# Three changes together: an odd-frequency transform at the front, expert rows gathered by lower and higher expert, and column norms with a reworked router chain

## The chip, the core and the metric

The kernel runs on one core of a Trainium2 chip. The time is the device time of one execution in microseconds. In the rows PE is TensorE, PEld its weight loads, DVE VectorE, ACT ScalarE, POOL GpSimd and SP the sync engine; "q" behind an engine means its sequencer, which issues DMAs. Only the order that semaphores force holds between engines; each engine runs its own instructions in the order in which they are written.

## The reference

The program is one inference step of two layers on 128 prompt and 256 sample tokens, 1024 features, all in float32. What matters here, cut:

```python
h = rmsnorm(x, norm_g[l, 0]) * (1 + sc1) + sh1      # sh, sc, g: six rows of silu(cond) @ ada_w[l] + ada_b[l]
out = even_mixer(h) if l % 2 == 0 else odd_mixer(h)  # attention + Hyena, or a recurrent block
x = x + g1 * out
h = rmsnorm(x, norm_g[l, 1]) * (1 + sc2) + sh2
x = x + g2 * moe(h, router_w, router_b, moe_w_gate[l], moe_w_up[l], moe_w_down[l])

def moe(h, ...):                                     # 16 experts in 4 groups, two experts per token
    scores = sigmoid(h @ router_w); sel = scores + router_b
    best = argmax(sum of the two largest sel of each group)
    idx = top_k(sel inside the best group, 2); w = scores[idx] / sum(scores[idx])
    return sum over the two experts of w * (silu(h @ w_gate) * (h @ w_up)) @ w_down

def bidir_long_conv(u, h_fwd, h_bwd, d):             # Hyena: rfft of length 2L, product, irfft
    return causal_fft_conv(u, h_fwd) + flip(causal_fft_conv(flip(u), h_bwd)) + u * d
```

## The kernel before

Tokens lie in three chunks of 128 (chunk 0 prompt, 1 and 2 sample). All five engines have programs written out by hand; there is no scheduler. The stages in order:

**Front.** PE needs the Hyena filters: a small sine network (L562, with DVE and ACT between its layers), 12 matrix products (`filters`, L537), DVE's decay and the sums and differences of forward and backward filters (L1295 to 1301), then `spectra` (L545), which multiplies them with tables of cosines and sines. Frequency 0 and the last one share a row of the table, so four further products with a single output row keep the last frequency's value (`c0`), and a row is zeroed and mended later (L418, L1623). Between these, `ada0` multiplies 24 pieces of 1 MB of layer 0's modulation weights, through a ring of four buffers that SP refills when PE has used one (L289). Filters wait for `filt_ld`, three transfers that ACT issues behind its first wait (L1005 to 1007).

**Input projection** (L796), with the last ten `ada0` pieces between its first five tiles; then Hyena with its two transforms (L833, DVE's products L1603), attention with the pieces of `ada1` between, and the output projection. DVE's `gated` adds the result to `x` (L1376).

**Norm and router.** `norm` (L1338) scales each chunk by its 1/rms and applies scale and shift rows in two passes over 1024 columns. PE transposes (L612), ACT and DVE copy to `hT`, and `router` (L590) takes `hT` as the stationary side and 16 router columns as the moving side, 24 products. DVE's `router` (L1391) is a chain of small drained steps that finds the two experts, with 48 values per row. PE then sums the choices over tokens with nine products (L640), DVE makes slots and counts (L1438 to 1451) and, behind the branch on the counts, the one-hot matrices `place` (L1492).

**Experts.** Six `gather` products sets (L691) sort the rows of `h` into expert order. SP streams 6 MB of weights per expert into two sets of buffers (`experts`, L307): an expert's buffers are refilled when PE or ACT says that it is used. Per expert, PE does `gate_up`, two transposes and `down`; an expert with over 64 rows takes two halves. ACT copies the result to `y_h`, and POOL stores it to a DRAM table `y_rows` with two DMAs (L463, L467). After the last store POOL fetches, for each chunk, each token's two rows with indirect DMAs (L473); ACT scales the first by its gate (L1146) and DVE adds the second, multiplies by the `g2` row and adds to `x` (L1579, L1456, L1458), 1024 columns each.

Layer 1 has the recurrent block in place of attention and Hyena, and the same norm, router and expert stages.

## Time and profile before

| | |
|---|---|
| median of three runs | 1224.53 us (1223.38 to 1227.7) |
| the profiled execution | 1224.34 us, span 1222.7 us |
| busy: PE, PEld, DVE, ACT, POOL | 86%, 47%, 29%, 19%, 10% |
| granted clock of TensorE, mean | 0.928 of full |
| DMA read from HBM | 304.5 MB, 262 GB/s over the span |
| the chain that ended last | PE 63%, DMA 14%, DVE 8%, SP's sequencer 5%, ACT 4% |

A share of busy time is a mean over stages with different limits. What a stage loses is read from the waits of the engine that is followed next in the chain: PE in the front, DVE and PE by turns in the router, the weight stream with PE in the experts, POOL and then DVE behind them.

### The profile page before, as it was taken

The page shows a single profiled execution, that of the slowest core. Times are in us where ns is not written, and L with a number is a line of the kernel's source. Part 1 is how long each engine was busy: PE and PEld are TensorE (multiplying, and loading weights), DVE is VectorE, ACT ScalarE, POOL GpSimd, SP SyncE. Part 2 cuts the span into 40 slices and gives each one's busy share as a digit, 9 for nine tenths or more (in the row PEclk, how much of TensorE's full clock was granted, in tenths as well). Part 3 has the DMA queues.
Part 4 walks back from the last instruction along what each step waited for, and adds up shares of the span by engine and source line. Part 5 has one row for each costly group of instructions (what it writes and reads, how often), then busy time and mean ns, then how long its engine had stood idle before and what let it go on. Part 6 is the DMA issues. An engine that isn't in the chain of part 4 may idle for free.

```text
span 1222.7 us, 14613 instructions
## 1 busy us (share of the span) xinstructions
PE 1057.3 (86%) x5446; PEld 580.7 (47%) x5447; DVE 356.1 (29%) x741; ACT 230.9 (19%) x430; POOL 117.8 (10%) x188
## 2 busy tenths in 40 slices
PE   4898999978998899998889639996988998999780
PEld 1233555425454676554445325553465664555440
DVE  3522310363836610000000064378254000000004
ACT  1230110100412011111001051793110111001012
POOL 5003320003000100001000240000000001001002
PEclk9899999988999699999889969998978999999995
DMA  8789592247573548999999962211080999999974
GB/s 307 271 314 252 196 326 82 87 147 279 210 260 135 213 181 323 357 409 413 413 413 414 353 250 77 69 69 69 0 344 11 405 402 410 413 373 398 414 306 163
DMA packets 118424, 321.73 MB, mean 263 GB/s; under 512 B 8680, under 2 KB 9769, under 8 KB 111642
## 3 DMA queue, kind: packets, MB, share of 16 engines
q1 hardware_dynamic: 105584, 286.32, 61.4%
q0 software_dynamic: 10016, 32.64, 8.0%
q10 hardware_dynamic: 2762, 1.92, 0.6%
q8 instruction: 42, 0.69, 0.2%
q14 instruction: 20, 0.16, 0.0%
HBM read 304.50 MB, written 16.36 MB: 262 GB/s over the span
## 4 chain that ended last, share of the span: by engine, by line
PE 63%; DMA 14%; DVE 8%; SPq 5%; ACT 4%; issue 3%; DVEq 2%; POOL 0%; ACTq 0%; POOLq 0%
PE ps L497 21%; PE ps L717 18%; PE ps L749 7%; PE ps L628 7%; DMA W<-in_moe_w_up 7%; PE ps L698 6%; SPq L318 2%; DMA W<-in_a_in_w 2%; PE ps L527 2%; SPq L323 2%; DMA W<-in_ada_w 1%; DMA mods<-in_hy_d 1%; PE ps L514 1%; DMA mods<-in_ada_w 1%; DMA W<-y_rows,row_i 1%
## 5 line engine op out<-in xcount | busy, mean ns | idle before, releaser
L497 PE MATMUL ps<-hT,W 128*128 128x384 f32 (+1 forms) x596 | 201.9, 498 | 5.3 <-ACT hT L1042 3.4
L717 PE MATMUL ps<-W,hT 128*64 128x256 f32 x1280 | 149.1, 394 | 18.6 <-DMA W<-in_moe_w_up 18.5
L497 PEld LDWEIGHTS ps<-hT,W 128*128 128x128 f32 x596 | 113.8, 193 | 92.9 <-issue 12.4
L717 PE MATMUL ps<-W,mods 128*64 128x256 f32 x1152 | 134.9, 395 | 14.5 <-DMA W<-in_moe_w_up 10.9
L749 PE MATMUL ps<-W,mods 128*64 128x512 f32 x608 | 136.3, 593 | 2.6 <-ACT mods L1102 2.6
L1527 DVE TENSOR_TENSOR mods<-mods,ps 128x256 f32<-128x256 f32 x38 | 15.5, 420 | 401.0 <-ACT mods L1092 401.0
L717 PEld LDWEIGHTS ps<-W,hT 128*64 128x64 f32 x1280 | 94.5, 142 | 69.1 <-issue 28.2
L717 PEld LDWEIGHTS ps<-W,mods 128*64 128x64 f32 x1152 | 85.1, 143 | 60.6 <-issue 24.0
L628 PE MATMUL ps<-W,hT 128*128 128x512 f32 x192 | 86.0, 605 | 10.3 <-DVE hT L1757 9.2
L467 POOL DMA_DIRECT2D y_rows<-hT x52 | 27.3, 525 | 613.2 <-ACT hT L1123 610.9
L749 PEld LDWEIGHTS ps<-W,mods 128*64 128x64 f32 x608 | 43.1, 137 | 77.0 <-issue 73.5
L698 PE MATMUL ps<-E,h 128*128 128x256 f32 x288 | 68.2, 397 | 4.3 <-DVE E L1499 4.3
L698 PEld LDWEIGHTS ps<-E,h 128*128 128x128 f32 x288 | 56.2, 198 | 17.2 <-DVE E L1499 6.1
L628 PEld LDWEIGHTS ps<-W,hT 128*128 128x128 f32 x192 | 36.5, 193 | 58.2 <-issue 56.7
L1092 ACT ACTIVATE mods<-ps 128x256 f32<-128x256 f32 x32 | 12.2, 382 | 183.4 <-PE ps L717 183.4
L497 PE MATMUL ps<-h,W 128*128 128x512 f32 (+2 forms) x120 | 38.6, 483 | 7.6 <-DVE h L1305 6.1
L588 PE MATMUL ps<-const 128*128 128x512 f32 x70 | 39.9, 728 | 2.8 <-ACT hT L1123 1.2
L497 PE MATMUL ps<-W 64*128 64x128 f32 (+5 forms) x180 | 36.5, 400 | 4.0 <-DVE W L1620 4.0
L497 PEld LDWEIGHTS ps<-W 64*128 64x128 f32 (+2 forms) x180 | 25.7, 206 | 21.4 <-issue 11.2
L1123 ACT ACTIVATE hT<-ps 128x512 f32<-128x512 f32 x32 | 19.1, 596 | 80.5 <-PE ps L749 80.5
L527 PE MATMUL ps<-mods,scT 128*2 128x512 f32 x192 | 26.0, 622 | 8.7 <-DMA mods<-in_ada_w 8.4
L612 PE MATMUL ps<-const,h 128*128 128x128 f32 x72 | 12.6, 339 | 24.1 <-DVE h L1336 21.1
(270 smaller groups left out, 929.6 us busy)
## 6 DMA issues: line engine op xcount, KB each, us to landing
W<-in_moe_w_gate SPq DMA_DIRECT2D x32, 2048.0 KB, 12.3
W<-in_moe_w_up SPq DMA_DIRECT2D x32, 2048.0 KB, 14.4
W<-in_moe_w_down SPq DMA_DIRECT2D x32, 2048.0 KB, 16.0
mods<-in_ada_w SPq DMA_DIRECT2D x30, 1024.0 KB, 4.9
W<-in_ada_w SPq DMA_DIRECT2D x18, 1024.0 KB, 8.6
W<-in_a_in_w SPq DMA_DIRECT2D x6, 2048.0 KB, 14.2
mods<-mod_rows POOLq DMA_DIRECT2D x4, 2048.0 KB, 12.0
W<-in_c_in_w SPq DMA_DIRECT2D x4, 2048.0 KB, 12.6
```

The source lines that it names most:

```text
L318: sp.dma_start(wu[b], wu_d[e]).then_inc(gu_ld[b], 16)
L323: sp.dma_start(wd[b], wd_d[e]).then_inc(dn_ld[b], 16)
L467: pool.dma_start(dst[0, a, :, 0:1, :], y_h[64 * a:64 * a + 64, b, 0:1]).then_inc(q[f"y_st{b}"], 16)
L497: last = nc.tensor.matmul(out, a, b, start=(i == 0), stop=(i == len(pairs) - 1))
L527: last = nc.tensor.matmul(ps[32 * j:32 * j + 2, 7 - b % 2, :], lhs, ada_w1[p % 2][:, j * 512:(j + 1) * 512], start=(k == 0), stop=(k == KD ...
L588: nc.tensor.matmul(ps[:, bank, :], ident, const[:, 0:512], start=True, stop=True)
L628: m_ = nc.tensor.matmul(ps[:, t, :], catT[:, k, c * P:(c + 1) * P], wout[:, k, half * 512:(half + 1) * 512], start=first and k == ks[0], s ...
L698: last = nc.tensor.matmul(ps[:, bank, col:col + 2 * P], h[:, c, P * (4 * (u % 2) + k):P * (4 * (u % 2) + k) + P], place[:, u // 2 % 2, c, ...
L717: last = nc.tensor.matmul(ps[64 * fh:64 * fh + 64, B_GU[r], col:col + 256], tok[:, k // 4, k % 4, :], w[:, k, 256 * fh:256 * fh + 256], st ...
L749: last = nc.tensor.matmul(ps[64 * dh:64 * dh + 64, B_DN[r], :], actT_h[:, r, k % 2, 64 * (k // 2):64 * (k // 2) + 64], wd[b][:, k, 512 * d ...
L1123: A(y_h[:, b, 0, :], ps[:, B_DN[0], :], ACT.Copy).then_inc(q["y_ev"], 1)
L1527: return V.tensor_tensor(act_h[:, r, :], silu_h[:, r, :], ps[:, B_GU[r], 256:512], ALU.mult)
```

## The change

Three parts come in one.

**Front.** The transform takes odd frequencies (2k+1)/(4L) instead of k/(2L): all rows are then complex, and the single-row products, the zeroing and the mending go. `spectra` has 12 entries instead of 16, chunk 0's first, each waiting for the filters that it reads. `d` is added through a spare row of the filter product. ACT issues the three filter transfers ahead of its first wait, and SP the network's four small ones first. `ada0` pieces move: 11 and 12 lie between the transposes, 13 to 23 between six projection tiles.

**Column norms and the router.** `norm` is gone: all norms go through `scaled` (one pass), and scale and shift are applied as per-partition columns while the transposed tiles leave PSUM, in eight pieces of 128 columns a chunk. The columns are stored to DRAM, loaded as rows and transposed by PE. The gather still needs modulated rows: POOL makes them in place (`h_rows`) once PE has transposed a chunk. The router product has the router weights stationary, in four column groups, and a second product folds the four partial sums. DVE's chain has fewer steps, tells PE when the choices are known (not the gates), the counting takes four products, and the first `place` stands ahead of the branch.

**Experts.** Gathers 2 and 3 move behind the second `gate_up`. ACT stores the results that it has copied. Rows of each token's lower expert, whose number is at most 14, are fetched when 15 experts are stored, and DVE adds them (`back_lo`) ahead of the higher expert's rows.

```diff
-        ang = 2 * np.pi * ((t * k) % n) / n
+        ang = 2 * np.pi * ((t * (2 * k + 1)) % (4 * L)) / (4 * L)
...
+            def h_rows(i):
+
+                pool.wait_ge(s["mod_dma"], 32 * ((i + 1) // 2))
+                for c in range(TC):
+                    m = min(c, 1)
+                    pool.wait_ge(s["tr_mm"], 6 * i + 2 * c + 2)
+                    gp.tensor_tensor(h[:, c, :], h[:, c, :], mods[:, m, 4, :], ALU.mult)
+                    pool.drain()
+                    gp.tensor_tensor(h[:, c, :], h[:, c, :], mods[:, m, 3, :], ALU.add).then_inc(s["h_rows"], 1)
...
-            pool.wait_ge(s["spec_ev"], 16)
-            for n in range(2):
-                gp.memset(spec[0:1, n, 1, 0:2, :], 0.0).then_inc(s["spec_fix"], 1)
...
+                    pool.wait_ge(q["y_st0"], 32 * NBODY)
+                    pool.wait_ge(q["y_st1"], 32 * (NBODY - 1))
                     for c in range(TC):
...
+                        gp.indirect_dma_start(back_lo[:, c, :], None, y_d[0:(NE - 1) * 2 * CAP],
+                                              bass.IndirectOffsetOnAxis(ap=row_i[:, c:c + 1], axis=0)).then_inc(q["lo_ld"], 16)
+                    pool.wait_ge(q["y_st1"], 32 * NBODY)
+                    for c in range(TC):
+                        gp.indirect_dma_start(total[:, c, :], None, y_d,
+                                              bass.IndirectOffsetOnAxis(ap=row_i[:, TC + c:TC + c + 1], axis=0)).then_inc(q[f"back_ld{c}"], 16)
...
-                last = mm(ps[:, c, 0:NE], [(hT[:, k, c * P:(c + 1) * P], rw[:, k, :]) for k in range(KD)])
...
+                for k in range(2):
+                    for j in range(4):
+                        last = nc.tensor.matmul(ps[32 * j:32 * j + 32, 6, c0_ * P:c1_ * P], rw[:, 2 * j + k, :],
+                                                hT[:, 2 * j + k, c0_ * P:c1_ * P], start=(k == 0), stop=(k == 1))
...
+                    last = nc.tensor.matmul(ps[:, c, 0:NE], rt_part[:, c * P:(c + 1) * P], fold4, start=True, stop=True)
...
-                for c in range(TC):
-                    mm(ps[:, c, 0:NE], [(ones, R["t1"][:, a, :]) for a in range(c)] + [(tri, R["t1"][:, c, :])])
-                mm(ps[:, 3, 0:NE], [(ones, R["t1"][:, a, :]) for a in range(TC)]).then_inc(s["pos_mm"], 1)
-                keep_clock(3, 7)
+                mm(ps[:, 3, 0:64], [(ones, t1pad[:, 32:96]), (ones, t1pad[:, 16:80]), (ones, t1pad[:, 0:64]),
+                                    (tri, t1pad[:, 48:112])]).then_inc(s["pos_mm"], 1)
+                keep_clock(3, 5)
...
+                        dst = y_d.rearrange("(e r s) (a n) -> e a s r n", r=2, s=CAP, a=2)[bass.ds(e, 1)]
+                        with act.If(n > CAP):
+                            act.wait_ge(q["y_ev"], e + 2)
+                            for a in range(2):
+                                act.dma_start(dst[0, a], y_h[64 * a:64 * a + 64, b]).then_inc(q[f"y_st{b}"], 16)
...
-                        V.scalar_tensor_tensor(h[:, c, :], x[:, c, :], rstd[:, c:c + 1], mods[:, cond, lo + 1, :], ALU.mult, ALU.mult)
-                        v.drain()
-                        V.tensor_tensor(h[:, c, :], h[:, c, :], mods[:, cond, lo, :], ALU.add).then_inc(s["norm_h"], 1)
...
+                    m = min(c, 1)
+                    for k in range(4, KD):
+                        last = V.tensor_scalar(hT[:, k, c * P:(c + 1) * P], ps[:, bank[2 * c + 1], (k - 4) * P:(k - 3) * P],
+                                               mod_col(i, 1, k, m), mod_col(i, 0, k, m), ALU.mult, ALU.add)
...
+                    for a, part in enumerate((back_lo, total)):
+                        for c in range(TC):
+                            if a:
+                                v.wait_ge(q[f"back_ld{c}"], 16)
+                            else:
+                                v.wait_ge(q["lo_ld"], 16 * TC)
+                            V.scalar_tensor_tensor(part[:, c, :], part[:, c, :], gate2[:, a, c:c + 1], mods[:, min(c, 1), 5, :],
+                                                   ALU.mult, ALU.mult)
+                            v.drain()
+                            last = V.tensor_tensor(x[:, c, :], x[:, c, :], part[:, c, :], ALU.add)
```

How the instructions stand. First PE in the front, from the last filter product on, before (L497 with `h` or `hT` is `spectra`, L514 is `ada0`; in brackets the semaphores that are waited for):

```order
L497 MATMUL ps<-E,mods 128x512 [waits filt_dec] x4
L514 MATMUL ps<-W,scT 2x512 [waits ada_ld0]
L514 MATMUL ps<-W,scT 2x512 x3
L497 MATMUL ps<-h,W 128x512 [waits filt_sd,filt_dec,tables_ld]
L497 MATMUL ps<-h,W 128x512 x3
L514 MATMUL ps<-W,scT 2x512 [waits ada_ld1]
```

The same place now (`spectra` is L515, `ada0` L532):

```order
L515 MATMUL ps<-E,mods 128x512 [waits filt_dec] x4
L532 MATMUL ps<-W,scT 2x512 [waits ada_ld0]
L532 MATMUL ps<-W,scT 2x512 x3
L515 MATMUL ps<-h,W 128x512 [waits filt_dec,filt_sd,tables_ld]
L515 MATMUL ps<-hT,W 128x512 [waits filt_dec,filt_sd]
L532 MATMUL ps<-W,scT 2x512 [waits ada_ld1]
```

The first spectrum was chunk 1's, behind all filters; now it is chunk 0's one product, and `filt_sd` is waited for at the count of that chunk. Next POOL, from layer 0's second set of modulation biases on, before (L401 stores modulation rows; L453 is the expert branch):

```order
L395 DMA c<-in_norm_g 1x16x32 x4
L401 DMA mod_rows<-c 3x1x512 [waits ada_row]
L401 DMA mod_rows<-c 3x1x512 x7
L453 TENSOR_LOAD counts [waits pos_ready,zero_st]
L453 COMPARE_AND_BRANCH
```

And now (L428 and L430 are `h_rows`, L420 the column rows):

```order
L405 DMA c<-in_norm_g 1x16x32 x4
L428 TENSOR_TENSOR h<-h,mods 128x1024 [waits tr_mm,mod_dma]
L430 TENSOR_TENSOR h<-h,mods 128x1024
L428 TENSOR_TENSOR h<-h,mods 128x1024 [waits tr_mm]
...
L411 DMA mod_rows<-c 3x1x512 [waits ada_row]
L411 DMA mod_rows<-c 3x1x512 x7
L420 DMA rows_m<-mod_rows 16x128 [waits mod_st,modt_ev]
L420 DMA rows_m<-mod_rows 16x128 x3
L483 TENSOR_LOAD counts [waits pos_ready,zero_st]
```

Six POOL operations of 1024 columns (a pair for each of three chunks) now lie beside DVE's router chain. Last PE at the start of the experts, before (L698 `gather`, L717 `gate_up`, L732 transposes):

```order
L717 MATMUL ps<-W,mods 64x256 x32
L698 MATMUL ps<-E,h 128x256 [waits pc_ev_l0,p_ready_l0]
L698 MATMUL ps<-E,h 128x256 x11
L689 TENSOR_LOAD counts x2
L735 COMPARE_AND_BRANCH [waits tr_ev_l0,act_ready_l0]
L732 MATMUL ps<-const,mods 128x128 x2
```

And now (L730 `gather`, L749 `gate_up`, L764 transposes, L785 the branch of `down`):

```order
L749 MATMUL ps<-W,mods 64x256 x32
L719 TENSOR_LOAD counts x2
L767 COMPARE_AND_BRANCH [waits tr_ev_l0,act_ready_l0]
L764 MATMUL ps<-const,mods 128x128 x2
...
L730 MATMUL ps<-E,h 128x256 [waits pc_ev_l0,p_ready_l0]
L730 MATMUL ps<-E,h 128x256 x11
L730 MATMUL ps<-E,h 128x256 [waits pc_ev_l0,p_ready_l0]
L730 MATMUL ps<-E,h 128x256 x11
L785 COMPARE_AND_BRANCH [waits y_ev_l0,tr_ev_l0,dn_ld0]
```

Between the first `gate_up` and its transposes no gather stands any more, and gathers 2 and 3, which use the same PSUM banks, follow each other directly.

## Rows read from the trace of the kernel before

**Rows 1.** Stretches, all engines: PE, PEld, DVE, ACT, POOL busy; clock, DMA share, GB/s
```profile
0.00:25.00 25.00, 7.67 (x23) 1.33 (x24) 8.84 (x19) 2.65 (x5) 16.39 (x33) 1.00 0.82 282
575.00:600.00 25.00, 18.03 (x106) 9.06 (x104) 1.20 (x3) 2.30 (x5) 2.08 (x4) 0.80 1.04 415
```

**Rows 2.** PE's waits, 0 to 240 us: us in total, times, longest
```profile
PE ps L497 <- DMA mods<-in_hy_d: 8.0, 1, 8.0
PE ps L497 <- DVE h L1305: 6.1, 1, 6.1
...
PE ps L514 <- DMA W<-in_ada_w: 2.5, 2, 2.1
```

**Rows 3.** Timeline of the front: start, us, engine, line, operation, [idle before <-releaser]
```profile
8.69 0.34 ACTq L1007 DMA_DIRECT2D mods<-in_hy_d  x1
...
18.22 0.52 ACT L1011 ACTIVATE mods<-mods 64x384 f32<-64x384 f32 x1 [6.82 <-DVE mods L1282]
...
47.52 5.10 PE L497 MATMUL ps<-h,W 128*128 128x512 f32 x8 [6.11 <-DVE h L1305]
...
60.90 2.31 PE L497 MATMUL ps<-h,W 128*1 128x512 f32 x5
...
64.42 3.70 PE L497 MATMUL ps<-h,W 128*128 128x512 f32 x8
```

**Rows 4.** Timeline, DVE and POOL side by side
```profile
10.49 0.35 DVE L1282 TENSOR_SCALAR mods<-mods 64x384 f32<-64x384 f32 x1
...
17.03 0.95 POOL L413 MEMSET c<- 64x1024 f32 x1
17.28 0.91 DVE L1282 TENSOR_SCALAR mods<-mods 64x384 f32<-64x384 f32 x1
...
147.99 8.76 POOL L437 TENSOR_TENSOR E<-E,const 128x448 f32<-128x448 f32 x8
```

**Rows 5.** Timeline of Hyena's products
```profile
239.96 0.68 DVE L1623 TENSOR_TENSOR W<-ps,c 1x512 f32<-1x512 f32 x1
...
275.27 1.54 PE L527 MATMUL ps<-mods,scT 128*2 128x512 f32 x8 [4.17 <-DMA mods<-in_ada_w]
```

**Rows 6.** Timeline of layer 0's router, and of layer 1's first norm
```profile
383.69 1.23 DVE L1376 TENSOR_TENSOR x<-x,W 128x1024 f32<-128x1024 f32 x1
...
406.15 0.21 DVE L1395 TENSOR_TENSOR E<-E,rbias 128x48 f32<-128x48 f32 x1 [1.54 <-ACT E L1048]
...
413.61 0.21 DVE L1420 TENSOR_TENSOR E<-E 128x48 f32<-128x48 f32 x1
...
415.05 3.47 PE L497 MATMUL ps<-E,const 128*128 128x16 f32 x18 [1.56 <-DVE gates L1428]
...
425.15 12.31 PE L698 MATMUL ps<-E,h 128*128 128x256 f32 x48 [1.94 <-DVE E L1499]
...
718.63 0.16 DVE L1334 RECIPROCAL small<-small 128x1 f32<-128x1 f32 x1
...
725.94 4.51 PE L497 MATMUL ps<-hT,W 128*128 128x384 f32 x8 [1.91 <-ACT hT L1042]
```

**Rows 7.** Timeline: SP issues weights; ACT empties a gather
```profile
390.39 4.92 SPq L318 DMA_DIRECT2D W<-in_moe_w_up  x1
...
432.32 1.02 ACT L1077 ACTIVATE mods<-ps 128x1024 f32<-128x1024 f32 x1 [26.20 <-PE ps L698]
```

**Rows 8.** Timeline behind the last expert of layer 0
```profile
689.18 3.65 PE L749 MATMUL ps<-W,mods 128*64 128x512 f32 x16 [1.38 <-ACT mods L1102]
...
694.43 1.11 POOL L467 DMA_DIRECT2D y_rows<-hT  x2 [3.79 <-ACT hT L1123]
...
699.44 1.03 POOL L473 DMA_INDIRECT W<-y_rows,row_i  x1 [3.91 <-DMA y_rows<-hT]
...
706.05 1.15 ACT L1146 ACTIVATE W<-W,E 128x1024 f32<-128x1024 f32 x1 [12.28 <-DMA W<-y_rows,row_i]
707.23 1.28 DVE L1579 SCALAR_TENSOR_TENSOR W<-W,E 128x1024 f32<-128x1024 f32 x1 [22.06 <-ACT W L1146]
```

More of the change, by code:

```diff
@@ L269, in build @@
         UNITS = ((0, 0), (0, 1), (1, 0), (1, 1))
+        SPEC = [(n, a, 0) for n in range(2) for a in range(2)] + [(n, a, c) for n in range(2) for a in range(2) for c in (1, 2)]
         NBODY = NE // 2
@@ L764, in body @@
                             if b < len(gathers):
-                                gather(gathers[b])
+                                for u in gathers[b]:
+                                    gather(u)
                             down(i, b, n[b])
@@ L938, in _ @@
             moe(0)
+            pe.wait_ge(s["ada_row"], 6)
+            column_transpose(64, 7)
             transposes(2)
@@ L1013, in sumsq @@
             def sumsq(i, given=None, base=0):
+                if i:
+                    A(small[:, 40 + i:41 + i], eps_c, ACT.Sqrt)
                 for c in range(TC):
@@ L1376, in gated @@
                     V.tensor_tensor(x[:, c, :], x[:, c, :], otmp[:, c, :], ALU.add).then_inc(s["out_x"], 1)
+                    if l == 0 and c == 0:
+                        columns(0)
             def first_max(dst, vals, mx, rank, n):
@@ L1448, in moe, with places @@
-                V.tensor_copy(cnt_f[:, NE:2 * NE], off_a[0:1, :])
-                v.drain()
-                V.tensor_copy(counts[:, :], cnt_f)
-                v.drain().then_inc(s["pos_ready"], 1)
+                def places(j):
+                    if j > 1:
+                        v.wait_ge(q["pc_mm"], 2 * j - 2)
+                    for c in range(TC):
+                        V.tensor_scalar(place[:, j % 2, c, :], slot2, slot_j[j][:, 0, c:c + 1], None, ALU.is_equal)
+                    v.drain()
+                    for c in range(TC):
+                        last = V.scalar_tensor_tensor(place[:, j % 2, c, :], slot2, slot_j[j][:, 1, c:c + 1],
+                                                      place[:, j % 2, c, :], ALU.is_equal, ALU.add)
+                    last.then_inc(q["p_ready"], 1)
```

429 lines of the change are left out of this document (210 added, 219 removed).

## The prediction

> **What bounds the kernel now.** I read the chain of waits first, then PE's waits stage by stage, then timelines of the stretches that the diff touches. Four different things end last. In the front it is PE: within the first 240 us its longest waits are 8.0 us for the transfer of `hy_d`, 6.1 us for a small DVE operation that adds `d` to the filters, and 2.5 us in all for modulation pieces [rows 2]. In the two routers it is a relay: from the last addition to `x` (383.69 + 1.23 = 384.92) to the first gather (425.15) 40.2 us pass [rows 6], and the weight stream, which has filled both buffers by then, stands still. In the experts it is the stream: 415 GB/s at a DMA share of 1.04 [rows 1], so that stage moves as a block with its first gather. Behind the last expert it is POOL's stores and fetches, then DVE, from PE's last products at 689.18 to 718.6 [rows 6, 8]. All this is on the path, so what goes there is gained unless the next wait is close.
>
> **Front.** (a) The `hy_d` transfer was issued at 8.69 [rows 3] into queues already full of pieces; now it and its two neighbours go out some 5 us earlier, before them. What is late next is the sine network, whose last ACT step ends at 18.74 [rows 3]. PE's filter products started when the 8.0 us wait ended, at 25.2, so at most 25.2 - 18.8 = 6.4 us are gained. Against it: the 1.3 MB of filter weights and decay (64x2048 and 384x512 floats) now go ahead of the first pieces, and PE must use pieces 0 and 1 between the network's layers and ahead of the filters. At the 282 GB/s of the first 25 us [rows 1] that is 4.6 us, leaving 1.8. I take 4.5, nearer the upper end, as the network's own four transfers go first. The Trainium skill ("DMA: Bandwidth & Descriptors", section "Issuing engines are not separate DMA queues") says that transfers run on the same 16 DMA engines and interleave, whichever engine issued them, which speaks against counting the whole 6.4: by it the earlier issue only changes who waits, and the term would be 1.8. The trace's 0.82 share in those 25 us [rows 1] leaves it some room.
> (b) The addition of `d` goes into the filter product, and the first spectra need chunk 0 alone: the 6.1 us wait goes. Behind that wait PE's clock had fallen; the eight passes there took 5.10 us, eight later ones 3.70 [rows 3]. 6.1 + 1.4 = 7.5.
> (c) The single-row products are twelve passes (six per filter order), five in 2.31 us [rows 3], so 0.46 each: 5.5.
> (d) Of the 2.5 us for pieces in the projection [rows 2] I count 1.5 as gone, since each piece is used one tile later; the ring itself is the same.
> Sum 4.5 + 7.5 + 5.5 + 1.5 = 19.0, between 12 (a at its lower end, and 3 us of new waits for pieces, which PE now asks for faster) and 22.
>
> **Hyena.** Two mending operations stood between DVE's products of the first transform and PE: 0.68 us each [rows 5] and a drain, 1.5 in all. The second transform gains nothing: there PE waits 4.2 us for a piece of layer 1's modulation at 275.27 [rows 5], later than DVE.
>
> **Router, per layer.** From the end of the addition to `x`: the new norm, eight-piece copies included, is what layer 1's first norm already does, 718.63 to 725.94 = 7.3 us [rows 6]; an ACT table load now ahead of the copies adds about 0.9. The last router products are 16 passes and the fold six; a pass with 16 columns took 3.47/18 = 0.19 [rows 6], so 4.2, and a copy and the sigmoid 0.9. DVE can thus begin 13.3 us after 384.92, at 398.2 (406.15 before). Its chain from there to the known choices was 406.15 to 413.8 = 7.7 [rows 6], less six narrow operations and a copy, 6.5 now. Counting: 8 passes, 1.6. To the first `place` it was 425.15 - 418.52 = 6.6 [rows 6]; less four drained steps of 0.28, the branch (about 1) and the slot row (0.6), 3.9. Were that all, the gather would start at 398.2 + 6.5 + 1.6 + 3.9 = 410.2: a gain of 15 us. PE's filler products (seven, then three) fit beside DVE.
> But POOL's six operations lie beside this. POOL took 8.76 us for eight of 448 columns [rows 4], 1.1 each; 1024 columns at that rate are 2.5, six 15.0. They begin when PE has transposed chunk 0 (2.3 us after 384.92) and end at about 402.6. No row of the trace shows a DVE operation with two SBUF inputs beside a POOL operation that reads SBUF, and nearly all of the chain are of that kind. Bounds: they run side by side (410.2), or DVE passes one such operation between two of POOL's, so that at 402.6 only some 0.5 us of the chain is done and 6.0 remain (402.6 + 6.0 + 1.6 + 3.9 = 414.1). The nearest row: a DVE operation that takes 0.35 us alone took 0.91 when it met a POOL memset, and ended 0.2 us after it [rows 4]. It waited the whole of it. I therefore take the upper bound: 425.15 - 414.1 = 11.0, less 0.2 for DVE's own delays to POOL: 10.8 per layer, 21.6 in all. The gather also waits for `h_rows`, done at 402.6, which costs nothing.
> The Trainium skill ("SBUF — State Buffer", section "Who interferes with whom") says it outright: a DVE instruction with two SBUF inputs contends with a GpSimd instruction that reads SBUF, and the loser blocks for the whole instruction. By that rule the sum is the one I take, without it rival B.
>
> **Start of the experts, per layer.** Moving gathers 2 and 3 takes no work from PE. It opens two gaps: behind the first `gate_up` nothing covers silu, product and transposes (about 1.1 us), and gather 3 must wait until ACT has emptied gather 2's banks, 1.02 us [rows 7] and a semaphore. The first `down`, which frees the buffer that the stream waits for next, comes 2.3 us later: +4.6 for both layers, at least 0 if the stream covers it.
>
> **Behind the experts, per layer.** ACT now issues the stores: after expert 14's copy, two issues and a branch (about 1.2 us) stand ahead of the copy of expert 15's transposes, for which PE already waits [rows 8]. The fetch of the lower rows starts about 5 us after expert 14's result (POOL's stores at 694.43 to the first fetch at 699.44 [rows 8]): at 693.5. Three fetches 1.3 apart, the last landing 5.3 us after its issue (706.05 - 700.8), are there at 701.4. DVE then needs 1.28 + 1.23 and gaps per chunk, 8.0 for the lower and 8.0 for the higher part, whose rows are there by then: 717.5 against 718.7. The lower part is not hidden; what was saved in ACT's scaling and DVE's third pass comes back as three chunks more. Gain 1.2 per layer, 2.4; bounds: 6 per layer if the lower part were hidden, -3 if ACT's stores land later than POOL's.
>
> **Sum.** -19.0 - 1.5 - 21.6 + 4.6 - 2.4 = -39.9 from the profiled execution's 1224.3, which lies 0.2 us under the median: 1184.5.
>
> **Rivals.**
> B: POOL and DVE run side by side. The gather starts 3.7 us earlier in each layer: 1177. For it: no row shows this pair of operations in conflict. Against it: the memset [rows 4].
> C: The front is fed too slowly. PE now asks for pieces 4 to 12 about 19 us sooner, while the first transfers still lie ahead in the queues; half of the front's gain comes back as waits for pieces: 1194. For it: the 0.82 share [rows 1]. Against it: PE waited only 2.5 us for pieces before [rows 2].
> D, slower: ACT is held at its own stores. SP's issue of a weight block took 4.92 us at 390.39, because its queue was full [rows 7]; were each of the 64 stores held like that, ACT's copy of the next expert's transposes would come 9.8 us later, and as a `gate_up` of about 7 us covers it, PE would lose about 3.4 us with each of 32 experts: some 108 us, half of it beside waits for weights, 55. That gives 1184.5 + 55 = 1240. It decides from about 1.3 us per expert, 40 us in all, that is stores held for 3.9 us each. Against it: ACT's issue at 8.69, into full engines, took 0.34 us [rows 3], and a store has few descriptors.
> That a part does nothing (the lower fetch, or the earlier issue) lies within A's own range.
>
> **How the numbers follow.** A (as summed) 0.58, 1184.5, its own range 1174 to 1197; B 0.20, 1177; C 0.14, 1194; D 0.05, 1240; 0.03 for something not seen, of either sign. The low end is B with a front of 22 and half of the hidden tail, 1163; the high end C with POOL's operations slower than their width says (3 us each, 3 us later per layer), 1201. Outside are D and about as much below. 0.3% is about what a measurement of this kernel can tell from no change: faster 0.93, the same 0.02, slower 0.05.
>
> **What would show it.** PE's first filter product near 20 us and the first projection tile near 67 (with no wait on DVE between); `h_rows` of 2.5 us each, DVE's two-input operations of the chain stretched to 2 us or more until POOL ends, and tight after it; the gather about 29 us after the addition to `x`; gaps of 1 us behind the first `gate_up` and between gathers 2 and 3; at the end, DVE on lower rows when the higher rows have landed. The prediction is wrong if the chain shows no stretched operation (B), if PE waits for pieces in the spectra (C), or if ACT's issues in the experts last over 3 us (D).

## The result, and the profile after

The changed kernel takes 1213.0 us (median of four runs, 1208.4 to 1214.0) against 1224.6 us: a ratio of 0.9896, interval 0.9878 to 0.9914. It is faster by 11.6 us, not by the 40 us of the forecast, and it lies above the range of 1163 to 1201 us. The profiled execution took 1212.4 us, with a span of 1210.5 us.

What was saved and what was lost, by stages of the spans. The column "changed, buffers back" is a run of the next section: the changed kernel with its large buffers back where they lay before, and nothing else changed.

| stage (us) | before | changed | changed, buffers back | forecast of the change |
|---|---|---|---|---|
| start to the last addition to `x`, layer 0 | 384.9 | 369.4 | 366.4 | -20.5 |
| from there to the first gather, layer 0 / 1 | 40.2 / 39.7 | 35.1 / 32.0 | 35.6 / 31.4 | -10.8 each |
| first gather to the end of the last `gate_up`, 0 / 1 | 258.9 / 254.4 | 269.9 / 261.4 | 262.1 / 258.4 | +2.3 each |
| from there to the last row addition, 0 / 1 | 34.7 / 33.6 | 35.4 / 30.9 | 33.6 / 30.6 | -1.2 each |
| layer 1 up to its last addition to `x` | 168.9 | 169.0 | 167.8 | 0 |
| end of the kernel | 7.3 | 7.3 | 7.3 | 0 |

The front of the changed kernel, in the timeline of PE (start, duration, engine, line, operation, output <- input, sizes, and in brackets the idle time ahead and who ended it):

```profile
20.98 5.43 PE L515 MATMUL ps<-E,mods 128*128 128x512 f32 x8 [1.41 <-ACT mods L1046]
67.69 2.50 PE L515 MATMUL ps<-hT,W 128*128 128x384 f32 x7 [1.50 <-ACT hT L1073]
```

The filter products start 4.3 us earlier than before (25.24), the projection 18.1 us earlier (85.79 before). PE's waits up to 240 us (line, who ended the wait, us in total, times, longest), which answer to [rows 2]:

```profile
PE ps L520 <- DMA hyp<-in_hy_freq: 7.8, 1, 7.8
PE ps L532 <- DMA mods<-in_ada_w: 4.7, 1, 4.7
PE ps L515 <- DMA W<-in_a_in_w: 4.5, 1, 4.5
PE ps L532 <- DMA W<-in_ada_w: 2.2, 1, 2.2
```

The waits for `hy_d` and for the addition of `d` are gone. In the projection PE now waits 4.7 us for a piece of the modulation and 4.5 us for a block of projection weights.

The transfers, by stretches (busy time of PE, its weight loads, DVE, ACT and POOL with counts, then the granted clock, the DMA share and GB/s), which answer to [rows 1]:

```profile
0.00:25.00 25.00, 11.62 (x29) 3.11 (x31) 9.29 (x23) 2.65 (x5) 16.43 (x33) 1.00 0.89 305
384.00:387.00 3.00, 3.00 (x8) 1.33 (x7) 2.78 (x5) 0.00 (x0) 2.85 (x2) 1.00 1.04 387
575.00:600.00 25.00, 19.34 (x110) 9.19 (x108) 1.70 (x4) 2.73 (x6) 0.00 (x0) 0.82 1.04 397
```

This is the line that the forecast has no counterpart for. At 575 us the experts' stream moves 397 GB/s where it moved 415, at the same share of 1.04. It is slow already at 384 us (387 GB/s), while the first two experts are loaded and no result is stored yet. The kernel before, in the same situation (the stream filling its buffers ahead of the first gather):

```profile
405.00:408.00 3.00, 3.00 (x8) 1.87 (x8) 1.47 (x11) 0.21 (x1) 3.00 (x7) 0.50 1.06 413
```

The router of layer 0, in the timeline of all engines, which answers to [rows 6]:

```profile
368.19 1.23 DVE L1405 TENSOR_TENSOR x<-x,W 128x1024 f32<-128x1024 f32 x1
371.62 2.72 POOL L428 TENSOR_TENSOR h<-h,mods 128x1024 f32<-128x1024 f32 x1 [102.76 <-PE ps L643]
380.63 4.95 DVE L1436 TENSOR_TENSOR E<-E 128x12 f32<-128x12 f32 x6
380.71 2.41 POOL L430 TENSOR_TENSOR h<-h,mods 128x1024 f32<-128x1024 f32 x1 [6.37 <-issue]
388.05 2.22 DVE L1415 TENSOR_TENSOR E<-E,const 128x12 f32<-128x12 f32 x1
390.34 0.17 DVE L1417 TENSOR_REDUCE E<-E 128x3 f32<-128x12 f32 x1
390.39 2.34 POOL L430 TENSOR_TENSOR h<-h,mods 128x1024 f32<-128x1024 f32 x1
390.58 2.17 DVE L1419 TENSOR_TENSOR E<-E 128x12 f32<-128x12 f32 x1
404.52 10.60 PE L730 MATMUL ps<-E,h 128*128 128x256 f32 x48 [0.47 <-issue]
```

The same steps in the kernel before:

```profile
406.44 0.63 DVE L1399 TENSOR_TENSOR E<-E 128x12 f32<-128x12 f32 x6
407.93 0.17 DVE L1384 TENSOR_TENSOR E<-E,const 128x12 f32<-128x12 f32 x1
```

Beside POOL's operations, DVE's single operations with two inputs take 1.8 to 2.2 us where they took 0.17, and the six that follow each other without a drain (L1436) take 4.95 us together where they took 0.63. The operation between them with one input (L1417) keeps its 0.17. POOL's six take 2.3 to 2.7 us each, where the forecast has 2.5. But POOL stands still for 6.37 us between its first and its second, and so ends at 392.7, 23.3 us behind the addition to `x`, not 17.7. In layer 1 the same hole is 2.45 us long.

The end of layer 1, in PE's timeline, which answers to [rows 8]:

```profile
1175.63 0.44 PE L764 MATMUL ps<-const,mods 128*128 128x128 f32 x2
1179.42 6.42 PE L781 MATMUL ps<-W,mods 128*64 128x512 f32 x16 [3.35 <-ACT mods L1136]
```

PE waits 3.35 us for the copy of the last expert's transposes, since ACT issues two stores and passes a branch ahead of it, and then the last `down` runs at a granted clock of 0.50 (6.42 us; 3.65 before).

### The profile page after: what moved, and what is told of

Same layout as the page of the kernel before. It is cut to its first block, busy times and chain, and to the rows that moved or that the text cites. A ratio compares the mean times of both kernels' runs of the same rounds, so it can differ in the third digit from the quotient of the medians.

```text
span 1210.5 us, 14337 instructions
## 1 busy us (share of the span) xinstructions
PE 1030.8 (85%) x5384; PEld 557.6 (46%) x5385; DVE 369.1 (30%) x749; ACT 231.1 (19%) x448; POOL 114.9 (9%) x140
## 4 chain that ended last, share of the span: by engine, by line
PE 64%; DMA 16%; DVE 6%; ACT 5%; SPq 3%; issue 2%; DVEq 2%; POOL 0%; ACTq 0%
PE ps L515 20%; PE ps L749 18%; DMA W<-in_moe_w_up 9%; PE ps L660 7%; PE ps L781 6%; PE ps L730 5%; DMA mods<-in_ada_w 3%; DMA W<-in_a_in_w 2%; PE ps L545 2%; PE ps L532 2%; SPq L333 1%; SPq L328 1%; DVE x L1627 1%; DMA W<-y_rows,row_i 1%; DVEq L1626 1%
## 5 line engine op out<-in xcount | busy, mean ns | idle before, releaser
L515 PE MATMUL ps<-hT,W 128*128 128x384 f32 (+1 forms) x596 | 203.4, 501 | 7.9 <-DMA W<-in_a_in_w 4.5
L749 PE MATMUL ps<-W,hT 128*64 128x256 f32 x1280 | 154.9, 405 | 26.0 <-DMA W<-in_moe_w_up 25.4
L515 PEld LDWEIGHTS ps<-hT,W 128*128 128x128 f32 x596 | 114.9, 194 | 96.3 <-issue 15.4
L749 PE MATMUL ps<-W,mods 128*64 128x256 f32 x1152 | 134.1, 393 | 17.5 <-DMA W<-in_moe_w_up 13.7
L781 PE MATMUL ps<-W,mods 128*64 128x512 f32 x608 | 139.1, 604 | 6.4 <-ACT mods L1136 6.4
L749 PEld LDWEIGHTS ps<-W,hT 128*64 128x64 f32 x1280 | 97.6, 146 | 79.4 <-issue 40.5
L749 PEld LDWEIGHTS ps<-W,mods 128*64 128x64 f32 x1152 | 85.3, 142 | 62.6 <-issue 26.2
L730 PE MATMUL ps<-E,h 128*128 128x256 f32 x288 | 64.7, 382 | 4.1 <-ACT mods L1111 2.4
L730 PEld LDWEIGHTS ps<-E,h 128*128 128x128 f32 x288 | 53.9, 190 | 15.9 <-issue 9.0
L487 POOL DMA_INDIRECT W<-y_rows,row_i x6 | 5.9, 984 | 527.7 <-DMA y_rows<-hT 526.4
L428 POOL TENSOR_TENSOR h<-h,mods 128x1024 f32<-128x1024 f32 x6 | 14.5, 2418 | 262.2 <-PE ps L643 262.2
L515 PE MATMUL ps<-W 64*128 64x128 f32 (+5 forms) x180 | 33.6, 381 | 2.1 <-DVE W L1669 2.1
L605 PE MATMUL ps<-const 128*128 128x512 f32 x62 | 33.7, 695 | 1.6 <-DVE W L1403 0.8
L1157 ACT ACTIVATE hT<-ps 128x512 f32<-128x512 f32 x32 | 19.1, 596 | 82.7 <-PE ps L781 82.7
L515 PE MATMUL ps<-h,W 128*128 128x512 f32 (+1 forms) x108 | 31.9, 458 | 1.5 <-ACT W L1208 0.8
L515 PEld LDWEIGHTS ps<-W 64*128 64x128 f32 (+2 forms) x180 | 24.5, 199 | 17.9 <-issue 10.9
## 6 DMA issues: line engine op xcount, KB each, us to landing
W<-in_moe_w_gate SPq DMA_DIRECT2D x32, 2048.0 KB, 14.6
W<-in_moe_w_down SPq DMA_DIRECT2D x32, 2048.0 KB, 17.5
```

Source lines behind the costliest of these rows:

```text
L428: gp.tensor_tensor(h[:, c, :], h[:, c, :], mods[:, m, 4, :], ALU.mult)
L515: last = nc.tensor.matmul(out, a, b, start=(i == 0), stop=(i == len(pairs) - 1))
L605: nc.tensor.matmul(ps[:, bank, :], ident, const[:, 0:512], start=True, stop=True)
L730: last = nc.tensor.matmul(ps[:, bank, col:col + 2 * P], h[:, c, P * (4 * (u % 2) + k):P * (4 * (u % 2) + k) + P], place[:, u // 2 % 2, c, ...
L749: last = nc.tensor.matmul(ps[64 * fh:64 * fh + 64, B_GU[r], col:col + 256], tok[:, k // 4, k % 4, :], w[:, k, 256 * fh:256 * fh + 256], st ...
L781: last = nc.tensor.matmul(ps[64 * dh:64 * dh + 64, B_DN[r], :], actT_h[:, r, k % 2, 64 * (k // 2):64 * (k // 2) + 64], wd[b][:, k, 512 * d ...
```

## The experiments

Each ratio is to the kernel before, run beside it; the runs of this section were made in three groups, in which that kernel took 1225.3, 1223.2 and 1222.9 us. So medians from different groups can be some 2 us apart for that alone.

**Where the slower stream comes from.** The stream is slow without stores, so I looked for what else a transfer can notice. The change makes `const` 16 columns longer, 64 bytes per partition, and the buffers are laid out one behind the other. In the memory layout of the program that was built, `x`, `h`, `hT`, `mods` and `W` began at multiples of 512 bytes before (`W` at 104,960 = 205 x 512); now each begins 64 bytes behind one. The first run moves one small buffer behind the large ones:

```diff
-        rbias = sb("rbias", NE)[:, :]          # ahead of x, h, hT, mods, W
...
+        rbias = sb("rbias", NE)[:, :]          # behind gates, the last buffer there
```

> The changed kernel with one line moved: the 64 bytes per partition of `rbias` are allocated behind all other buffers, so that `x`, `mods`, `W` and the rest begin again at a multiple of 512 bytes, as before the change; the 16 new columns of `const` had pushed them 64 bytes off it. No instruction changes. Theory P (place): transfers that land 64 bytes off such a boundary move fewer bytes at the same DMA share. In the changed kernel the weights ran at 384 to 400 GB/s at a share of 1.04 even in the stretch ahead of the first gather, where no store runs, against 403 to 415 before. Then the saturated windows go back to 403 to 415 GB/s, the experts to about 252 us per layer from first gather to last gate_up (260.5 now), some 7 us per layer and a few more in the projection: 1213 becomes 1192 to 1200. Rival S (stores): the stream is slowed by ACT's stores of the results; then the windows stay at 393 to 400 and the time at 1211 to 1215.

Measured: 1193.9 us, ratio to before 0.9744 (0.9718 to 0.9770), 19.1 us less than the changed kernel, with the same instructions in the same order. The stream:

```profile
381.00:384.00 3.00, 3.00 (x9) 1.28 (x7) 2.78 (x5) 0.00 (x0) 2.85 (x2) 1.00 1.05 409
575.00:600.00 25.00, 19.73 (x148) 11.39 (x150) 0.85 (x2) 1.75 (x4) 0.00 (x0) 0.93 1.04 412
```

The transfers take longer over the whole run, and not only in this stretch. The queue that carries the weights moves the same bytes in both (packets, MB, and the time that they took as a share of 16 engines' span), first changed, then with the buffers back:

```profile
q1 hardware_dynamic: 105584, 286.33, 63.5%
q1 hardware_dynamic: 105584, 286.33, 62.8%
```

Of spans of 1210.5 and 1193.3 us these are 769 and 749 us. PE's 64 products of a `gate_up` take 7.13 us in both.

The mirror, on the kernel before:

```diff
-        rbias = sb("rbias", NE)[:, :]
+        rbias = sb("rbias", 2 * NE)[:, 0:NE]
```

> The kernel before with one buffer made 64 bytes per partition longer (`rbias`, 32 columns of which 16 are used), so that every buffer behind it begins 64 bytes past a multiple of 512. No instruction changes, and the change under study is not in it. Theory P: saturated windows fall from 403 to 415 GB/s to about 393 to 400, and the time rises by 14 to 20 us, to 1239 to 1245. Rival S, and any rival that blames an instruction of the change: 1224, the same within 0.3%.

Measured: 1244.5 us, ratio 1.0163 (1.0137 to 1.0189): 19.2 us more, and nothing but addresses changed. The queue of the weights takes 62.4% of a span of 1243.3 us here and 61.4% of 1222.7 before, 776 against 751 us.

```profile
575.00:600.00 25.00, 20.29 (x138) 11.47 (x140) 0.85 (x2) 1.36 (x3) 2.12 (x4) 0.86 1.04 398
```

The rival, ACT's stores, tested by giving them back to POOL:

```diff
-                        with act.If(n > CAP):          # in y_out, behind the copy
-                            act.wait_ge(q["y_ev"], e + 2)
-                            for a in range(2):
-                                act.dma_start(dst[0, a], y_h[64 * a:64 * a + 64, b]).then_inc(q[f"y_st{b}"], 16)
...
+                    with pool.Fori(0, NBODY - 1) as i:
+                        for b in range(2):
+                            store(i * 2 + b, b)
+                    store(NE - 2, 0)                   # then the lower rows are fetched
```

> The changed kernel with the stores of the experts' results issued by POOL again, as before, instead of ACT; POOL fetches the lower rows behind the store of expert 14 and then stores expert 15. Buffers stay 64 bytes off. Rival S: windows in the experts go back to 403 to 415 GB/s, and the time falls by about 14 us to 1199. Theory P: the windows stay at 393 to 400; only the ends of the layers move, by the difference between the two engines' issue (at most 3 us a layer either way): 1208 to 1219.

Measured: 1214.4 us, ratio 0.9901 (0.9877 to 0.9925), the time of the changed kernel. The stream stays slow, so the stores have no part in it:

```profile
575.00:600.00 25.00, 19.03 (x126) 9.39 (x121) 1.70 (x4) 2.73 (x6) 1.55 (x3) 0.93 1.04 394
```

Which boundary counts: the kernel before again, with 128 and with 256 bytes more (`rbias` of 48 and of 80 columns).

> The kernel before with `rbias` 128 bytes per partition longer, so that the buffers behind it begin 128 bytes past a multiple of 512. A shift by 64 bytes cost 19.2 us. Theory 1 (only a multiple of 512 is fast): 1239 to 1246 here too. Theory 2 (what counts is a smaller boundary, 128 bytes): 1224, no change. Theory 3 (the cost falls with the size of the piece that is cut off): between the two, 1228 to 1236.

> The same with 256 bytes. Theory 1: 1239 to 1246. Theories 2 and 3: 1224 to 1228.

Measured: 1244.6 us (ratio 1.0157, 1.0109 to 1.0205) with 128 bytes, 1223.7 us (ratio 1.000, 0.9979 to 1.0021) with 256. First the stretch of the one, then of the other:

```profile
575.00:600.00 25.00, 21.26 (x146) 11.03 (x142) 1.70 (x4) 1.75 (x4) 1.04 (x2) 0.93 1.05 394
```

```profile
575.00:600.00 25.00, 19.54 (x126) 10.73 (x128) 0.85 (x2) 1.32 (x3) 1.81 (x4) 0.80 1.04 414
```

None of the three theories fits both: 256 bytes past a multiple of 512 are as good as none, and 64 and 128 bytes cost about the same (19.2 and 21.8 us). The Trainium skill ("DMA: Bandwidth & Descriptors", section "How a descriptor splits into AXI transactions") says that a transfer is cut into transactions of 256 bytes which start at multiples of 256, so that a piece that starts elsewhere needs one more. The runs agree in the boundary. By that rule a piece of 2 KB would need nine transactions for eight, an estimate of 12% from the page; measured is 4% (413 to 397 GB/s). The rule speaks of what a transaction reads, while here the written side was moved: the runs show the boundary and its price, not that this rule is the reason.

**The router.** All from here on, but the first run, stand on the version with the buffers back, 1193.9 us. First POOL's six operations go to DVE, with the buffers still 64 bytes off:

```diff
-            h_rows(1)                                  # POOL, and h_rows(3)
...
+                for c in range(TC):                    # DVE, ahead of the wait for the scores
+                    V.tensor_tensor(h[:, c, :], h[:, c, :], mods[:, min(c, 1), 4, :], ALU.mult)
+                v.drain()
+                for c in range(TC):
+                    V.tensor_tensor(h[:, c, :], h[:, c, :], mods[:, min(c, 1), 3, :], ALU.add).then_inc(s["h_rows"], 1)
```

> The changed kernel with the six operations that modulate the rows of h (multiply and add, three chunks) moved from POOL to DVE, ahead of the router's scores. Buffers stay 64 bytes off. Theory L (lock): in the changed kernel DVE's small two-input operations take 1.7 to 2.5 us each beside POOL's instead of 0.17 to 0.21, so the chain of the router ends when POOL does, and POOL itself stood still for 6.4 us (layer 0) and 2.5 us (layer 1) after its first operation. With the six on DVE (1.23 us each as the kernel before showed, 7.4 in all, of which about 4 fit into DVE's wait for the scores) the chain needs its own 0.2 us steps again: first gather 27 us behind the last addition to x instead of 35.1 and 32.0, 13 us less in all, about 1200. Rival: the small operations are slow for a reason of their own (short rows of 12 elements); then they stay at 1.7 to 2.5 us, the 3.4 us of added DVE work come on top, and the time rises to about 1219.

Measured: 1209.3 us, ratio 0.9867 (0.9851 to 0.9884). DVE first, then PE:

```profile
378.70 3.50 DVE L1419 TENSOR_TENSOR h<-h,mods 128x1024 f32<-128x1024 f32 x3
385.96 0.63 DVE L1430 TENSOR_TENSOR E<-E 128x12 f32<-128x12 f32 x6
```

```profile
394.46 4.73 PE L593 MATMUL ps<-const 128*128 128x512 f32 x6
402.49 13.61 PE L718 MATMUL ps<-E,h 128*128 128x256 f32 x48 [3.30 <-DVE E L1489]
```

Without POOL beside it DVE's six narrow additions take 0.63 us together, not 4.95, and its `place` is done 27 us behind the addition to `x`, as expected. The gather starts only at 30.8 us, PE idles for 3.3 us ahead of it, and the gathers run at a fallen clock (0.50 at 402 us) for 13.6 us instead of 10.6: of 13 us expected, 3.7 were left by the medians. In the trace nothing is left by the first `gate_up`, which stands 1.3 us nearer to the addition to `x` than in the changed kernel in layer 0 and 1.3 us farther in layer 1. More filler products should cure the clock:

```diff
-                keep_clock(7, 5)
+                keep_clock(11, 5)
...
-                keep_clock(3, 5)
+                keep_clock(7, 5)
```

> The aligned version of the changed kernel (large buffers back on multiples of 512 bytes, 1193.9 us) with the six row operations on DVE, and 11 and 7 filler products in the two gaps of the router instead of 7 and 3, since with DVE's rows PE stood idle for 3.3 us ahead of the first gather and the gathers then took 13.6 us instead of 10.6 at a fallen clock. Theory 1 (the relay ends the router): the first gate_up comes about 43 us behind the last addition to x in layer 0 (47.8 now) and 42.4 in layer 1 (43.5 now), and all of it reaches the end: 1188. Rival 2 (the stream's pace through the experts is set by something else than its start, so an earlier gather is given back there, as DVE's rows alone gave 3.7 of the 13 us I had expected): from the last addition to x to the last gate_up stays at 297.7 and 289.9 us: 1193 to 1195.

Measured: 1189.4 us, ratio 0.9723 (0.9684 to 0.9763).

```profile
397.01 10.60 PE L718 MATMUL ps<-E,h 128*128 128x256 f32 x48 [1.44 <-DVE E L1489]
```

The gathers are back at 10.6 us, and the first `gate_up` comes 42.1 (layer 0) and 41.2 us (layer 1) behind the addition to `x`, against 47.8 and 43.5. Of these 8 us the medians show 4.5 and the ratios 2.6, with intervals that overlap; in the trace the rest is lost behind the last `gate_up` (0.4 and 0.7 us), in the front (0.7) and in layer 1's recurrent block (1.5), which the edit doesn't touch.

What POOL's hole goes with was tested by its order:

```diff
                 for c in range(TC):
...
-                    gp.tensor_tensor(h[:, c, :], h[:, c, :], mods[:, m, 4, :], ALU.mult)
-                    pool.drain()
-                    gp.tensor_tensor(h[:, c, :], h[:, c, :], mods[:, m, 3, :], ALU.add).then_inc(s["h_rows"], 1)
+                    gp.tensor_tensor(h[:, c, :], h[:, c, :], mods[:, min(c, 1), 4, :], ALU.mult)
+                pool.drain()
+                for c in range(TC):
+                    gp.tensor_tensor(h[:, c, :], h[:, c, :], mods[:, min(c, 1), 3, :], ALU.add).then_inc(s["h_rows"], 1)
```

> The aligned version of the changed kernel with POOL's six row operations in another order: three multiplications, a drain, three additions, instead of multiply, drain, add per chunk. In the traces POOL stands still for 6.4 us (layer 0) and 2.5 us (layer 1) between its first operation, a multiplication, and its second, the first addition. Theory A (the first addition is slow to start: its code has to come in): the hole moves with it, behind the third multiplication. Theory B (a drain, or whatever else follows POOL's first operation, stands still): the hole stays behind the first operation. Theory C (DVE keeps POOL from the buffer memory while it empties the transposes, which lasts until about 4.6 us behind the start of POOL's first operation): a hole behind the first operation of no more than 2.5 us in both layers, or none. Under A POOL ends at the same time as now, and the time stays at 1193.9; under C it ends up to 4 us earlier in layer 0, 1190 to 1192.

Measured: 1187.5 us, ratio 0.9702 (0.9661 to 0.9743).

```profile
367.61 7.34 POOL L427 TENSOR_TENSOR h<-h,mods 128x1024 f32<-128x1024 f32 x3 [102.76 <-PE ps L643]
381.33 6.94 POOL L430 TENSOR_TENSOR h<-h,mods 128x1024 f32<-128x1024 f32 x3 [6.37 <-issue]
863.38 6.98 POOL L427 TENSOR_TENSOR h<-h,mods 128x1024 f32<-128x1024 f32 x3 [159.61 <-PE ps L643]
872.80 6.94 POOL L430 TENSOR_TENSOR h<-h,mods 128x1024 f32<-128x1024 f32 x3 [2.45 <-issue]
```

Theory A's place: the hole moved with the first addition, and kept its 6.37 and 2.45 us. Its time was wrong, as the hole is now of use: DVE's chain begins in it at 0.17 us a step, and the gather comes at 30.4 and 30.8 us instead of 35.6 and 31.4. The Trainium skill ("GPSIMD Engine Reference", section "2.1 Instruction dispatch") says that the first call of a freshly loaded routine costs some 6 us that no instruction shows. That would fit the 6.37; 2.45 in layer 1, and 5.08 there in the run with POOL's stores, would not. The runs show what the hole goes with, not what fills it.

**The order of the gathers.**

```diff
                     gate_up(0, 0, count(0))
-                    body(0, gathers=((2, 3), (4,)))
+                    gather(2)
+                    body(0, gathers=((3,), (4,)))
...
-                    body(0, gathers=((2, 3), (4,)), first=True)    # ACT, which empties the gathers
+                    gathered(2)
+                    body(0, gathers=((3,), (4,)), first=True)
```

> The aligned version of the changed kernel with the order of the gathers put back: gather 2 right behind the first gate_up, gather 3 in its old place. By the prediction the new order costs 2.3 us per layer, so this version should come to 1189.3. In the aligned trace the stretch from the first gather to the end of the last gate_up is 3.3 (layer 0) and 4.0 us (layer 1) longer than before; if the order is the whole of it, up to 1186.6. Rival: the stream, not PE's order, sets the pace there, and the time stays at 1193.9 within 0.2%.

Measured: 1186.6 us, ratio 0.9694 (0.9655 to 0.9733). From the first `gate_up` to the end of the last it is 247.3 and 241.4 us, against 250.0 and 246.4. PE's timeline behind the first `gate_up`, with the gather in the gap and then in the version it is compared with, where 1.5 us stay empty:

```profile
413.06 7.13 PE L749 MATMUL ps<-W,mods 128*64 128x256 f32 x64 [1.56 <-issue]
420.12 5.45 PE L730 MATMUL ps<-E,h 128*128 128x256 f32 x24
```

```profile
414.22 7.13 PE L749 MATMUL ps<-W,mods 128*64 128x256 f32 x64 [1.56 <-issue]
422.87 0.44 PE L764 MATMUL ps<-const,mods 128*128 128x128 f32 x2 [1.52 <-DVE mods L1566]
```

The new order costs 7.6 us in these two stretches, 7.3 by the medians (6.1 by the ratios): the whole of what the experts lost.

**The wait for projection weights.**

```diff
+            pool.wait_ge(s["in_mm"], 23)
             for e in range(0, NE, 4):
                 pool.dma_start(y_half[1, :, e:e + 4], zero_src[:, None, :].broadcast_to([CAP, 4, D])).then_inc(s["zero_st"], 16)
```

> The aligned version of the changed kernel with POOL's four stores of zeros to the result rows held until the 23 tiles of the projection are through. In the aligned trace PE waits 4.4 us at 148 us for a block of projection weights, which it had hardly waited for before the change, while those stores (1 MB each) were issued at about 136 to 139. Theory Z: the stores delay the block; held back, the wait falls to at most 1.5 us, and the time by some 3 us to 1191. Rival: the block is late because it is issued late (its buffer comes free when PE has used the block before it), so the wait stays above 3.5 us and the time at 1193.9.

Measured: 1193.8 us, ratio 0.9764 (0.9723 to 0.9806). PE's waits between 60 and 240 us, first with the buffers back, then with the zeros held:

```profile
PE ps L515 <- DMA W<-in_a_in_w: 4.4, 1, 4.4
```

```profile
PE ps L546 <- DMA mods<-in_ada_w: 3.8, 2, 2.9
```

The wait for the block is gone, so the zeros did delay it. Most of it came back as a new wait for pieces of layer 1's modulation; the last addition to `x` is 2.6 us earlier in the trace, and neither the medians (0.1 us less) nor the ratios show a gain.

**Behind the experts.** DVE waits for the fetched lower rows chunk by chunk:

```diff
-                                v.wait_ge(q["lo_ld"], 16 * TC)
+                                v.wait_ge(q[f"lo_ld{c}"], 16)          # POOL's fetches count up one each
...
```

> The aligned version of the changed kernel with DVE waiting for the fetched lower rows chunk by chunk. In its trace DVE starts behind the last expert at 1170.9 us, when the third fetch (issued at 1165.6) has landed, and from there runs its twelve operations without a gap; the first fetch was issued 2.6 us earlier. Theory: DVE starts 2.6 us earlier in both layers and the ends move as much: 1188.7. Rival: the fetches land together, or the higher rows come too late to feed DVE without a gap, so that less than 1 us per layer is gained: 1192 to 1194.

Measured: 1191.0 us, ratio 0.9724 (0.9672 to 0.9776).

```profile
1164.10 1.28 DVE L1624 SCALAR_TENSOR_TENSOR W<-W,E,mods 128x1024 f32<-128x1024 f32 x1 [10.72 <-DMA W<-y_rows,row_i]
1173.36 1.28 DVE L1624 SCALAR_TENSOR_TENSOR W<-W,E,mods 128x1024 f32<-128x1024 f32 x1 [1.69 <-DMA W<-y_rows,row_i]
```

DVE starts earlier and then stands still for 1.7 us ahead of the first higher rows, which had been in time for the later start: the stretch behind the last `gate_up` falls by 2.6 and 1.8 us in the trace. Both answers were half right. The medians show 3.0 us and the ratios 2.4, with intervals that overlap.

**Together.** Buffers back, gather 2 first, products first, zeros later, lower rows by chunk.

> What the runs so far point to, together: large buffers on multiples of 512 bytes, gather 2 right behind the first gate_up, POOL's three multiplications ahead of its three additions, the stores of zeros behind the projection, and DVE waiting for the fetched lower rows chunk by chunk instead of for all three. From the aligned version (1193.9 us) these gave 7.3, 6.4, 2.6 (in the trace; its times do not show it) and, not tried yet, 2 x 2.6. If they add up: 1172 to 1176. Rival: the stream's pace takes part of it back, since both the earlier gather and the earlier first down only let the same stream start again sooner: 1178 to 1184.

Measured: 1178.5 us (1173.1 to 1182.4), ratio 0.9606 (0.9557 to 0.9655), faster than both kernels. It is 15.4 us under the version with the buffers back; alone, the steps gave 7.3, 6.4, 0.1 and 3.0, in all 16.8. By ratios it is 16.9 together and 11.2 in all alone, so the steps add up only within what such runs can tell. Most of what is missing against 1172 to 1176 is what the zeros and the lower rows fell short of by themselves. Whether the stream took part of it back, as the rival said, stays open: from the last additions to `x` to the last `gate_up`s the traces of gather 2 first and of products first are 7.5 and 9.3 us shorter, and that of all steps together 13.2, but one trace each can't settle 3.7 us.

## Why the prediction was wrong

**The step that failed is one that was not made.** The part on the change counts instructions and transfers, and says of the experts that the stage moves as a block with its first gather. It takes the stream's 415 GB/s for granted. The term for the experts was 4.6 us more in both layers, and 18.0 were measured: 10.7 from the buffers' place and 7.3 from the order of the gathers. The 16 columns that the change adds to `const` stand in no term; they move every large buffer behind them off a multiple of 256 bytes. That costs 19.1 us, by undoing it here and by doing it alone to the kernel before (19.2). The spans of the two traces, 17.2 us apart, say where in the changed kernel: 3.0 us in the front, 7.7 and 3.0 between first gather and last `gate_up`, 2.2 behind the last `gate_up`s, 1.2 in layer 1's recurrent block. (In the kernel before, shifted, the front alone loses 10.2.) Only rival D had the experts slower all along, by ACT's stores, and it lay outside the range; for something not seen a chance of 0.03 was left. With it the forecast would have been 1184.5 + 19.1 = 1203.6. Of the 9.4 us from there to 1213.0 the router explains 8.7; of the other terms two fell short and two went over, and they nearly cancel.

**The router** is the second step, a term with the right mechanism and the wrong size: 10.8 us per layer forecast, 4.6 and 8.3 measured with the buffers back. The stretched operations are there: 1.8 to 2.2 us beside POOL, 0.17 without. As the Trainium skill's page "SBUF — State Buffer" has it (section "Who interferes with whom"), those with two inputs are held and the reduction with one is not; the trace agrees in both. The forecast's rival B, the two engines side by side, is out. What failed is POOL's end. The forecast set six operations of 2.5 us one behind the other; the traces have 6.37 and 2.45 us of standstill between the first two. The shortfalls, 6.2 and 2.5 us, are just these holes.

**The front** came out near its sum, in part by luck. With the buffers back: filter products 4.3 us earlier (4.5 forecast), projection 18.0 (17.5 for a to c), last addition to `x` 18.5 against 20.5. In step a the reason given, that the network's own transfers go first, did not hold: in the changed kernel the network's first product waits until 7.82 us, 1.9 longer than before, and its last step ends at 20.92 (18.74 before). That takes 2.2 us off the 6.4. Step d, 1.5 us to be gained from pieces, missed in sign: a wait of 4.4 us for a block of weights came instead, caused by the stores of zeros that now fall together with it, and the projection ends only 14.6 us earlier. (Of the 2.5 us of waits that step d reads, 2.1 lie in the projection and 0.4 ahead of it; 1.3 more stand in the same answer under the buffer's other name, `mods`.) Hyena's first transform then gave 4.6 us where 1.5 were forecast. PE's sixteen products behind DVE's, before and with the buffers back:

```profile
249.63 9.88 PE L497 MATMUL ps<-W 128*128 128x512 f32 x16 [3.99 <-DVE W L1620]
233.19 7.13 PE L515 MATMUL ps<-W 128*128 128x512 f32 x16 [2.13 <-DVE W L1669]
```

The shorter wait gives 1.9 us and the clock 2.7: the granted clock was 0.50 from 249 to 255 us before, and 1.00 from 233 to 240 us here. The forecast counted this return of the clock at the filters and left it out here. In the changed kernel itself the shift made the projection's waits longer (4.7 for a piece, where the aligned version has 1.3), so that it looked as if rival C were at work; most of it was the place of the buffers.

**The start of the experts** lost 3.3 and 4.0 us where 2.3 each were forecast. The mechanism holds, as putting the order back regained it all. The gap behind the first `gate_up` is 1.5 us (1.1 forecast), the one ahead of gather 3 1.2; together they are layer 0's 2.7 us, while why layer 1 regained 4.9 was not tried.

**Behind the experts** 1.1 and 3.0 us were gained with the buffers back (1.2 each). ACT's two issues and branch ahead of the copy took 2 us (1.2 forecast): with the stores back on POOL, PE's wait there is 1.3 us in layer 0 (1.4 before). With the buffers back the last `down` ran at a clock of 0.50 behind that wait. The lower rows bound DVE's start, as said. Rival D, ACT held at its own stores, is out: no two issues took over 1.44 us in the changed kernel, and in layer 0's experts PE waited for ACT's copy only behind the last expert.

**In sum** with the buffers back: -18.5 - 12.9 + 7.3 - 4.2 - 1.1 = -29.4 us in the spans, against a forecast of -39.9. Two of the forecast's other sums do not come out of their terms, and neither bears on the time that was measured: its low end, 1177 less 3 for the front and 4.8 for half of the hidden tail, is 1169 and not 1163, and in rival D 9.8 less a `gate_up` of 7 leaves 2.8 us per expert, not 3.4.

## What to carry to other kernels

Before a change is priced, work out the start address of every buffer that transfers write, before and after: a few columns added to a small table can move all that lie behind it, and a stream that bounds a stage can then lose some per cent (4% here) with no instruction to see it by. Compare GB/s at the same DMA share before and after; where it falls, move the small odd-sized buffers behind the large ones. When two engines hold each other up, order the longer one so that its gaps fall where the other needs them.

## What the runs showed of the hardware that was not expected

- Transfers into buffers that begin 64 or 128 bytes past a multiple of 512 ran at 394 to 398 GB/s from 575 to 600 us, at a DMA share of 1.04 or 1.05; at offsets of 0 and of 256 bytes they ran at 412 to 415. Here that is worth 19 to 22 us of some 1220. All large buffers were moved together, so which of them counts was not tried.
- POOL stood still for 6.4 us (layer 0, in all eight traces in which it has these operations) and for 2.45 us (layer 1, in seven of them; 5.08 in the eighth) ahead of its first addition behind a multiplication, with nothing in the trace that it waited for.
- With the rows on DVE the first gather started 3.3 us behind the last filler product in both layers, though its first `place` was ready before that; with the buffers back and more fillers it was 1.4 and 1.3. A branch on the counts stands there; what holds PE was not tried.
